# A transformer layer with routed experts: the four pieces of each w_mod chunk go to four column groups, and the opening transfers change order

### What is the reference?

```python
mod_lat = (silu(c) @ w_mod + b_mod)[:, None, :]          # 1 x 6144, c is 1 x 1024, w_mod 1024 x 6144
mod_ctx = (silu(c_ctx) @ w_mod + b_mod)[None, None, :]
sh1, sc1, g1, sh2, sc2, g2 = split(mod_lat, 6, axis=-1)
csh1, csc1, ... = split(mod_ctx, 6, axis=-1)
u_l, q_l, k_l, v_l = split_projection((x * (1 + sc1) + sh1) @ w_in)       # x: 512 x 1024
u_c, q_c, k_c, v_c = split_projection((ctx * (1 + csc1) + csh1) @ w_in)   # ctx: 256 x 1024
# attention, pooling, output projection, layer norm; then the experts, with sh2, sc2, g2
```

### What does the change do?

silu(c) is copied into a zeroed buffer with 32 columns for each chunk (`cpad`), the first two of which hold c and c_ctx. The four pieces of a chunk are multiplied with it, piece q into partitions 32q to 32q+31 of bank 0. One copy brings out the whole bank, four transposes of 128 x 128 make the columns, and VectorE picks them from bank 4. In the queue, chunk 1 goes ahead of x, and the loads of chunks 4 to 7 and of the k/v weights go ahead of b_mod's rest and the small tables.

```diff
+        cpad = sb("cpad", DC * 32)
-        mrow = kq[0:2, 0:2048]
+        mrow = kq[:, 0:512]
@@ sync queue
-            sp.dma_start(wmod_a[0], wmod_v[:, 0, 0:2 * D]).then_inc(ld_wa[0], 16)
+            for k in range(2):
+                sp.dma_start(wmod_a[k], wmod_v[:, k, 0:2 * D]).then_inc(ld_wa[k], 16)
             sp.dma_start(xres[:, :].rearrange("p (t d) -> p t d", t=NT), x_v).then_inc(ld_x, 16)
-            for k in range(1, 4):
+            for k in range(2, 4):
                 sp.dma_start(wmod_a[k], wmod_v[:, k, 0:2 * D]).then_inc(ld_wa[k], 16)
             sp.dma_start(brow_a, bmod_v[0:1, 0:2 * D]).then_inc(ld_brow, 16)
             sp.dma_start(crow, ctx_v).then_inc(ld_ctx, 16)
+            for k in range(4, DC):
+                sp.wait_ge(moda_mm, k - 3)
+                sp.dma_start(wmod_a[k % 4], wmod_v[:, k, 0:2 * D]).then_inc(ld_wa[k % 4], 16)
+            sp.dma_start(win[:, :, 1024:PROJ], win_v[:, :, 1024:PROJ]).then_inc(ld_wkv, 16)
             sp.wait_ge(bc_zero, 1)
             sp.dma_start(bc[0:1, :], bmod_v[0:1, 2 * D:6 * D]).then_inc(ld_bias, 16)
...
                 sp.dma_start(pw[r:r + HD, col:col + HD], a["pool_w"][0, g]).then_inc(ld_small, 16)
-            for k in range(4, DC):
-                sp.wait_ge(moda_mm, k - 3)
-                sp.dma_start(wmod_a[k % 4], wmod_v[:, k, 0:2 * D]).then_inc(ld_wa[k % 4], 16)
-            sp.dma_start(win[:, :, 1024:PROJ], win_v[:, :, 1024:PROJ]).then_inc(ld_wkv, 16)
             sp.dma_start(win[:, :, 0:1024], win_v[:, :, 0:1024]).then_inc(ld_wqu, 16)
@@ gpsimd
+            nc.gpsimd.memset(cpad[:, :], 0.0).then_inc(cpad_zero, 1)
             nc.gpsimd.memset(ones[:, :], 1.0).then_inc(ones_set, 1)
@@ scalar
-            for q in range(2, 4):
-                nc.scalar.activation(mrow[:, 512 * q:512 * q + 512], PS[q][0:2, :], ACT.Copy).then_inc(moda_row, 1)
+            nc.scalar.activation(mrow, PS[0], ACT.Copy).then_inc(moda_row, 1)
@@ tensor
-            csv = csil[:, :].rearrange("p (k w) -> p k w", w=2)
+            csq = cpad[:, :].rearrange("p (k m) -> p k m", m=32)
...
-                    pe.wait_ge(c_silu, 1)
+                    pe.wait_ge(c_padded, 1)
...
-                    last = mm(PS[q][0:2, :], csv[:, k, :], wmod_a[k % 4][:, 512 * q:512 * q + 512], start=(k == 0), stop=(k == DC - 1))
+                    last = mm(PS[0][32 * q:32 * q + 32, :], csq[:, k, :], wmod_a[k % 4][:, 512 * q:512 * q + 512],
+                              start=(k == 0), stop=(k == DC - 1))
...
-                mm(PS[q][0:2, :], ones[0:1, 0:2], brow_a[:, 512 * q:512 * q + 512], start=False, stop=False)
+                mm(PS[0][32 * q:32 * q + 2, :], ones[0:1, 0:2], brow_a[:, 512 * q:512 * q + 512], start=False, stop=False)
...
-            for i in range(16):
-                last = tr(PS[4][:, 2 * i:2 * i + 2], mrow[:, P * i:P * i + P], ident[0:2, 0:2])
+            for i in range(4):
+                last = tr(PS[4][:, P * i:P * i + P], mrow[:, P * i:P * i + P], ident)
@@ vector
+            V.tensor_copy(cpad[:, :].rearrange("p (k m) -> p k m", m=32)[:, :, 0:2], csil[:, :].rearrange("p (k w) -> p k w", w=2)).then_inc(c_padded, 1)
...
-            for q in range(2):
-                V.tensor_copy(mrow[:, 512 * q:512 * q + 512], PS[q][0:2, :]).then_inc(moda_row, 1)
+            mcols = PS[4].rearrange("p (i q m) -> p q i m", i=4, q=4)
             dve.wait_ge(moda_tr, 1)
-            V.tensor_copy(modc[:, 0:16], PS[4][:, 0:16]).then_inc(moda_col, 1)
-            V.tensor_scalar(modc[:, 16:32], PS[4][:, 16:32], 1.0, None, ALU.add).then_inc(moda_col, 1)
+            V.tensor_copy(modc[:, 0:16].rearrange("p (q i w) -> p q i w", q=2, w=2), mcols[:, 0:2, :, 0:2]).then_inc(moda_col, 1)
+            V.tensor_scalar(modc[:, 16:32].rearrange("p (q i w) -> p q i w", q=2, w=2), mcols[:, 2:4, :, 0:2], 1.0, None, ALU.add).then_inc(moda_col, 1)
```

More of the change, by code:

```diff
@@ L250, in build @@
             "ones_set", "pw_zero", "bc_zero", "ld_bias", "iw_chain"))
-        c_sigmoid, c_silu = sem("c_sigmoid"), sem("c_silu")
+        c_sigmoid, c_silu, cpad_zero, c_padded = sem("c_sigmoid"), sem("c_silu"), sem("cpad_zero"), sem("c_padded")
         moda_mm, moda_row, moda_tr, moda_col = sem("moda_mm"), sem("moda_row"), sem("moda_tr"), sem("moda_col")
@@ L836, in _ @@
             for q in range(4):
-                mm(PS[q][0:2, :], ones[0:1, 0:2], brow_a[:, 512 * q:512 * q + 512], start=False, stop=False)
+                mm(PS[0][32 * q:32 * q + 2, :], ones[0:1, 0:2], brow_a[:, 512 * q:512 * q + 512], start=False, stop=False)
             for k in range(4, DC):
                 mod_a(k)
-            pe.wait_ge(moda_row, 4)
+            pe.wait_ge(moda_row, 1)
             pe.wait_ge(xtr_out, 12)
-            for i in range(16):
-                last = tr(PS[4][:, 2 * i:2 * i + 2], mrow[:, P * i:P * i + P], ident[0:2, 0:2])
+            for i in range(4):
+                last = tr(PS[4][:, P * i:P * i + P], mrow[:, P * i:P * i + P], ident)
             last.then_inc(moda_tr, 1)
@@ L1212, in _ @@
                             ALU.mult).then_inc(c_silu, 1)
+            dve.wait_ge(cpad_zero, 1)
+            dve.wait_ge(c_silu, 1)
+            V.tensor_copy(cpad[:, :].rearrange("p (k m) -> p k m", m=32)[:, :, 0:2], csil[:, :].rearrange("p (k w) -> p k w", w=2)).then_inc(c_padded, 1)
             dve.wait_ge(ld_temp, 16)
@@ L1227, in _ @@
                         V.scalar_tensor_tensor(tv[:, :, :, w], src[:, :, :, w], sc, gw, ALU.mult, ALU.mult).then_inc(tab_done, 1)
-            dve.wait_ge(moda_mm, DC)
-            for q in range(2):
-                V.tensor_copy(mrow[:, 512 * q:512 * q + 512], PS[q][0:2, :]).then_inc(moda_row, 1)
+            mcols = PS[4].rearrange("p (i q m) -> p q i m", i=4, q=4)
             dve.wait_ge(moda_tr, 1)
-            V.tensor_copy(modc[:, 0:16], PS[4][:, 0:16]).then_inc(moda_col, 1)
-            V.tensor_scalar(modc[:, 16:32], PS[4][:, 16:32], 1.0, None, ALU.add).then_inc(moda_col, 1)
+            V.tensor_copy(modc[:, 0:16].rearrange("p (q i w) -> p q i w", q=2, w=2), mcols[:, 0:2, :, 0:2]).then_inc(moda_col, 1)
+            V.tensor_scalar(modc[:, 16:32].rearrange("p (q i w) -> p q i w", q=2, w=2), mcols[:, 2:4, :, 0:2], 1.0, None, ALU.add).then_inc(moda_col, 1)
             dve.wait_ge(moda_col, 2)
```

### Where does the old version spend its time?

One profiled execution on the slowest core, in us unless ns is written; L12 is line 12 of the kernel. 1 busy time (PEld: TensorE's weight loads), 2 busy tenths in 40 slices (PEclk: granted clock), 3 DMA queues, 4 the chain that ended last, 5 costly groups with the idle time before them and its releaser, 6 DMA issues.

```text
span 1330.7 us, 14803 instructions
## 1 busy us (share of the span) xinstructions
PE 1233.5 (93%) x4482; PEld 652.6 (49%) x4483; DVE 544.6 (41%) x1314; ACT 248.9 (19%) x480; POOL 290.8 (22%) x203
## 2 busy tenths in 40 slices
PE   7997979999999989999999999999999999998580
PEld 2244548888544544444444444444444444443230
DVE  0248966555266643333333333333333333332125
ACT  2024354444300111111110111111101111110011
POOL 1026746000000012222212222222222222221112
PEclk9899999999999999999999999999999999999795
DMA  9804319100200369999999999999999999977634
GB/s 359 345 1 189 127 64 366 54 0 0 96 32 21 138 241 331 354 355 337 339 344 331 334 340 347 338 333 339 340 338 337 330 330 345 334 238 214 218 104 142
DMA packets 60967, 323.52 MB, mean 243 GB/s; under 512 B 12162, under 2 KB 12162, under 8 KB 32386
## 3 DMA queue, kind: packets, MB, share of 16 engines
q1 hardware_dynamic: 41348, 270.62, 51.8%
q0 software_dynamic: 19584, 52.46, 19.5%
HBM read 299.44 MB, written 42.47 MB: 257 GB/s over the span
## 4 chain that ended last, share of the span: by engine, by line
PE 83%; DVE 8%; DMA 5%; ACT 2%; issue 2%; SPq 0%; DVEq 0%; POOLq 0%; POOL 0%; ACTq 0%
PE psum L1020 35%; PE psum L1026 19%; PE psum L948 5%; PE psum L916 4%; PE psum L1109 4%; PE psum L996 4%; DVE stat L1248 3%; PE psum L878 3%; DMA acc_rows<-xm,sidx 3%; PE psum L810 2%; PE psum L938 2%; DMA xm<-h_rows,gidx 1%; PE psum L1121 1%; PE psum L902 1%; ACT ring L656 1%
## 5 line engine op out<-in xcount | busy, mean ns | idle before, releaser
L1020 PE MATMUL psum<-ring,lnr 128*128 128x512 f32 x1088 | 480.1, 594 | 0.1
L1020 PEld LDWEIGHTS psum<-ring,lnr 128*128 128x128 f32 x1088 | 202.1, 191 | 229.4 <-issue 229.4
L1026 PE MATMUL psum<-ring,vr 128*128 128x512 f32 x544 | 253.0, 608 | 4.3 <-DVE vr L1622 2.8
L1520 DVE SCALAR_TENSOR_TENSOR pmix<-psum,iw,pmix 128x256 f32<-128x256 f32 x64 | 30.9, 483 | 371.7 <-ACT pmix L767 371.7
L1026 PEld LDWEIGHTS psum<-ring,vr 128*128 128x128 f32 x544 | 99.2, 192 | 105.8 <-issue 104.1
L555 POOL DMA_INDIRECT acc_rows<-xm,sidx x64 | 102.6, 1603 | 150.7 <-DVE xm L1543 123.6
L1543 DVE TENSOR_TENSOR xm<-psum,bc 128x1024 f32<-128x1024 f32 x64 | 78.4, 1225 | 113.3 <-PE psum L1026 113.3
L758 ACT ACTIVATE lnr<-psum 128x512 f32<-128x512 f32 x128 | 69.5, 594 | 269.2 <-PE psum L1109 269.2
L499 POOL TENSOR_TENSOR bc<-ring,bc 128x4096 f32<-128x4096 f32 x8 | 72.9, 9115 | 124.3 <-ACT ring L656 124.3
L767 ACT ACTIVATE pmix<-psum 128x256 f32<-128x256 f32 x64 | 24.6, 384 | 388.8 <-PE psum L1020 388.8
L546 POOL DMA_INDIRECT xm<-h_rows,gidx x32 | 33.5, 1048 | 218.8 <-DVE gidx L1515 218.8
(11 more groups left out here) (229 smaller groups left out, 1136.1 us busy)
## 6 DMA issues: line engine op xcount, KB each, us to landing
ring<-in_w_gate_dram SPq DMA_DIRECT2D x68, 1024.0 KB, 6.3
ring<-in_w_up_dram SPq DMA_DIRECT2D x68, 1024.0 KB, 8.9
ring<-in_w_down_dram SPq DMA_DIRECT2D x68, 1024.0 KB, 9.9
ring<-in_w_mod_dram SPq DMA_DIRECT2D x8, 2048.0 KB, 7.4
ring<-in_w_mod_dram SPq DMA_DIRECT2D x8, 1024.0 KB, 11.0
xres<-in_x_dram SPq DMA_DIRECT2D x2, 2048.0 KB, 9.6
ring<-in_w_in_dram SPq DMA_DIRECT2D x1, 4096.0 KB, 24.8
ring<-in_w_out_dram SPq DMA_DIRECT2D x1, 4096.0 KB, 13.8
```

Of the source, the lines that this page charges most:

```text
L1020: last = mm(PS[bank].rearrange("p (u f) -> p u f", u=2), lhs(c), w[:, :, c, :], start=(c == 0), stop=(c == DC - 1))
L1026: last = mm(PS[bank + q], lhs[:, P * c:P * c + P], w[:, c, 512 * q:512 * q + 512], start=(c == 0), stop=(c == 1))
```

### What were the times without the change?

| what | value |
|---|---|
| median of 3 runs | 1336.05 us (1333.23 to 1336.11) |
| span of the profiled execution | 1330.7 us |
| busy: TensorE matmul / VectorE / ScalarE / GpSimd | 1233.5 / 544.6 / 248.9 / 290.8 us |
| first w_mod product starts | 8.96 us |
| first k/v product (line 878) starts | 54.16 us |
| bytes moved by DMA | 323.52 MB, mean 243 GB/s |

### What was expected?

Loads were to bind once TensorE's chunks shrank: pool_w near 41 us, table products 1.7, columns and first chunk 0.8, so k/v near 43.5 instead of 54.16; 1336.05 - 10.7 = 1325.4 us, range 1319 to 1335.

### Faster or slower?

About level: a run takes 0.41% less time than it did.

| what | before | after |
|---|---|---|
| median of 16 runs each | 1332.76 us | 1326.86 us |
| ratio, 95% interval | | 0.9959 (0.9947 to 0.9972) |
| span of the profiled execution | 1330.7 us | 1324.1 us |
| first k/v product starts | 54.16 us | 46.48 us |
| last of the k/v products done | 92.87 us | 84.19 us |

The kernel is faster by 5.9 us by the medians; the ratio says 0.41%, and by its interval the gain lies between 0.28% and 0.53%. It was forecast as 10.7 us. The kernel before was timed again beside the changed one: 1336.05 us was the median of its first three runs, 1332.76 us is that of all 16.

A forecast was written before the change was run, and what follows sets the result against it.

The forecast's parts named there:

- How fast a chunk becomes: w_mod products on TensorE: a chunk of about 3.5 us falls to between a quarter and a half, eight chunks to 7 to 16 us.
- the transfers bind next: Loads before the k/v projection: about 14.8 MB at 380 to 415 GB/s, up to k/v weights and small tables, landing near 40 us.
- the small tables hold back VectorE: Before the k/v projection: VectorE's table products, 1.7 us, wait for pool_w and stand ahead of the copy of the modulation columns.
- the last is issued at about 38 and lands near 41: Last small load, pool_w: small-load issue begins near 23 us, takes about 15 us, and pool_w lands near 41 us.
- The shift should be carried to the end: After the k/v projection starts: the 10.7 us gained there reaches the kernel's end, as the queue was idle from 62 us.
- The time itself: Whole kernel: 1336.05 us less 10.7 us gives 1325.4 us, range 1319 to 1335; chance of over 0.3% faster 0.78.
- the groups might not overlap: w_mod products on TensorE: 1334.5 us with hidden weight loads, 1341 with shown ones; chance within 0.3% 0.15, slower 0.07.

### Why was the prediction right in direction and too large?

**The main cause of the measured gain is the four column groups.** They take TensorE off the path that sets the start of the k/v projection: a chunk of w_mod, four float32 products of 512 columns, took 3.46 us one after another and takes 0.92 us in four column groups. With the groups alone, and the old order of the transfers, the kernel took 1323.6 us against 1333.1 us, and the first k/v product started at 44.06 us instead of 54.16. With the new order alone it took 1334.3 us, and that product started at 56.48 us. The whole change took 1326.9 us against 1332.8 us, with the start at 46.48 us, so the new order is no part of the gain: on top of the groups it made the start 2.4 us later.

**How fast a chunk becomes** was forecast between a quarter and a half of its time, with a doubt whether the two records of one float32 product can overlap with others. It came out near a quarter (3.46 / 0.92 = 3.8, both at full granted clock): eight records, four products of two records, pass in little more than the time of two. The Trainium skill, "TensorE: Matmul & The Clock Gate", section "Packing small matmuls", reports 2.38 times for three column tiles of 512 columns; this trace shows 3.8 times for four.

**That the transfers bind next** was right, with the k/v weights landing near 40 us: they were there at 39.35 us, the last three chunks each started on the landing of their load, TensorE waiting up to 1.97 us for one, and the queue moved 377 to 425 GB/s from 20 to 40 us.

**That the small tables hold back VectorE** was right as a mechanism. The columns of the modulation were transposed at 37.7 us and copied at 45.6 us, because VectorE runs in order, its table products stand ahead, and the last of the small loads landed at 43.9 us. With the table products moved behind the modulation and nothing else changed, the k/v product started at 39.40 us and the kernel took 1320.5 us against 1333.1 us, so this wait costs the change 7.1 us at that product, more than the 5.9 us that it gained at the end.

**The step that failed is the size of one term: "the last is issued at about 38 and lands near 41".** This is the last small load, which VectorE's table products wait for. It was issued earlier, at 36.15 us: the small loads began at 24.93 us, not 23, but took 11.8 us to issue where 15 were counted. Its landing took 7.8 us, not 3, an error of 4.8 us, of which the earlier issue hid 1.9 us by luck. So the k/v product began at 46.5 us instead of 43.5, which is 3.0 of the 4.8 us (10.7 - 5.9) that are missing from the gain. No row stood behind the 3 us. The kernel before had a measured figure in its list of DMA issues, a median of 8.3 us from issue to landing for those four loads of 16 KB, and the changed kernel shows 7.5. Why so small a load takes so long in a full queue the runs don't separate. The load of the other projection weights is issued right behind it, at 36.79 us, and 16.3 MB had been moved by 44 us, while the loads up to pool_w add up to 15.0 MB by their sizes (the forecast had 14.8), so some of what was issued later had gone ahead.

**"The shift should be carried to the end"** held only in the main. The lead was 7.7 us at the first k/v product and 8.7 us when those products were done, as the half clock (1.2 GHz) lasted 3.6 us into them, against 5.6 us before. After the attention it was 8.6, and 7.3 once the output projection was under way (16 records took 8.05 us against 7.04, with a granted clock of 0.73 in the stretch where they start, against 1.00). It stayed there until about 1200 us and was 6.6 at the end. Near the end the down projection's groups of eight records took 3.7 us or over 5 us in either kernel: one pair stood 5.25 us before against 3.67 after, the next 3.69 against 5.38, and the two cancel. The 16 runs of each kernel spread over 7 to 8 us, so how much of the missing 1.8 us (7.7 - 5.9) belongs to the change is not settled; no run isolated it.

**The time itself, forecast as 1325.4 us and measured as 1326.9, came closer than the gain by luck.** The forecast started from 1336.05 us, the median of three runs, and the median of all 16 is 1332.76 us. From there a gain of 10.7 us would have given 1322.1 us.

**That the groups might not overlap**, for 1334.5 or 1341 us, did not happen: a chunk of 0.92 us rules it out.

### What carries over to other kernels?

Four thin float32 products (2 of 128 output columns) took 0.92 us in four column groups instead of 3.46, little more than a quarter, so look at what binds behind TensorE before counting the saving. Measure two changes apart: here the groups alone started the k/v product at 44.06 us, the groups with the new order at 46.48 us. When transfers are reordered, follow each engine's program order for waits on the loads that moved back: here the earlier weights were paid for with a wait of VectorE on tables that its next step didn't need. Take the landing of a small load in a full queue from its own row in the profile (8.3 us for 16 KB), not from bytes over bandwidth.

### What did the runs show of the hardware that was not expected?

- Column groups that share all rows of the array also overlap their weight loads with the matmuls: four loads showed 0.13 us together, and the next four came 0.43 us after them, which is what a single record took in one column group (10.39 us / 24). So the loads add nothing. One column group hides them too: loads of 0.09 us (w_mod) and of 0.19 us (k/v) both came with a record every 0.43 us. The Trainium skill, "TensorE: Matmul & The Clock Gate", section "The mechanism", lists from its traces that a load overlaps with running matmuls only where the row groups differ; here they don't, and the measurement decides. Timeline of the changed kernel, TensorE's weight loads:

```profile
21.69 0.13 PEld L812 LDWEIGHTS psum<-ring,cpad 128*32 128x32 f32 x4 [0.30 <-issue]
22.12 0.13 PEld L812 LDWEIGHTS psum<-ring,cpad 128*32 128x32 f32 x4 [0.30 <-issue]
```

- The b_mod product, one row deep and two columns wide, gained about as much: eight records in 1.04 us. One after another they took 4.39 us, but not all at full clock; at the 0.43 us that each of the first ones took, eight are 3.4 us. The granted clock fell although TensorE showed as busy all the time, and what it ran from 30.00 us was this product. Stretch of the kernel before:

```profile
32.00:34.00 2.00, 2.00 (x4) 0.19 (x2) 0.00 (x0) 0.00 (x0) 0.00 (x0) 0.63 1.03 422
```

- The issue of the small tables took 15.4 us of SyncE's time at the old place (5.83 to 21.19 us) and 11.8 us at the new one (24.93 to 36.75 us). No run shows why.
